# Modulation sums folded on DVE, squares of three norms pre-added by GpSimd, decay rates and the output operand moved into the merge

## The edit

It has five parts. (1) At the end of a modulation group DVE reduces each half's 1024 values in runs of 32 with a 32 x 32 turn of the result (`ada_fold`), and TensorE sums the partitions in four products of 32 columns (`fold_quarters`). (2) For three norms (after out, after the feed-forward, after the second output projection) GpSimd adds the squares of the first 13 tiles into `sum_t`, and TensorE takes that sum and the last three tiles. (3) GpSimd's modulation loads are interleaved with these adds. (4) The decay rates are computed in two parts at merge steps 7 and 10. (5) Three of the four pieces of the output projection's operand are split at merge step 15, and TensorE no longer waits for the last merge step before it starts on the output projection.

```diff
+POOLED = 13
+        fold_t = sb("fold_t", [P, P])
+        sum_t = sb("sum_t", [P, 2, T])
...
-                    if beat is not None and (beat + j) % BEATS == 0:
-                        ada_sums(2 + (beat + j) // BEATS)
+                    if beat == 0 and j == 5:
+                        ada_sums(2)
+                    if beat is not None and (beat + j) % BEATS == BEATS - 1:
+                        ada_sums(3 + (beat + j) // BEATS)
...
-            def double_sums(base):
+            def double_sums(base, n):
 
                 def add(k):
+                    if k < POOLED:
+                        return None
+                    if k == POOLED:
+                        pe.wait_ge(S["part"], n)
+                        mm(ps[:, 6, 0:T], ones[:, :], sum_t[:, 0, :], True, False)
+                        mm(ps[:, 5, 0:T], ones[:, :], sum_t[:, 1, :], True, False)
                     pe.wait_ge(S["sq"], base + 2 * k + 2)
-                    mm(ps[:, 6, 0:T], ones[:, :], tmp[:, k, :], k == 0, k == DC - 1)
-                    return mm(ps[:, 5, 0:T], ones[:, :], acts[:, k, :], k == 0, k == DC - 1)
+                    mm(ps[:, 6, 0:T], ones[:, :], tmp[:, k, :], False, k == DC - 1)
+                    return mm(ps[:, 5, 0:T], ones[:, :], acts[:, k, :], False, k == DC - 1)
...
+            def fold_quarters(h0, n, first, last):
+
+                rows = fold_t[:, 32 * h0:32 * (h0 + n)].rearrange("p (j r) -> p r j", r=4)
+                for r in range(4):
+                    m = mm(ps[32 * r:32 * r + 32, 7, 8 * h0:8 * (h0 + n)], cst("fold"), rows[:, r, :], first, last)
+                return m
+
             def ada_sums(g):
 
-                pe.wait_ge(S["ada"], 64 * (g + 1) - len(ON_PE))
+                pe.wait_ge(S["adaf"], g + 2)
                 pe.wait_ge(S["adacol"], g)
-                for h in range(HALVES):
-                    for b in range(8):
-                        m = mm(ps[:, 7, 8 * h + b:8 * h + b + 1], a_acc[:, h, b * P:(b + 1) * P], ones[:, 0:1],
-                               True, True)
-                m.then_inc(S["adaps"], 1)
+                fold_quarters(0, HALVES, True, True).then_inc(S["adaps"], 1)
...
             wait_freed(pe, GRP["out"] - 2)
-            wait_freed(pe, GRP["out"] - 1)
...
+                if n == 15:
+                    for j in range(3):
+                        merged_high(j)
                 split_to(base + 6 + AHEAD)
-            wait_freed(act, GRP["out"] - 1)
-            for j in range(4):
-                s = slice(4 * j, 4 * j + 4)
-                nc.scalar.activation(opa_hi[:, s, :], tmp[:, s, :], ACT.Copy).then_inc(S["nh"], 1)
+            merged_high(3)
...
+            def add_square(base, k, both):
+
+                step = 2 if both else 1
+                if k == 0:
+                    return
+                pool.wait_ge(S["sq"], base + step * k + step)
+                for x in range(step):
+                    src = tmp if x == 0 else acts
+                    ins = TT(sum_t[:, x, :], src[:, 0, :] if k == 1 else sum_t[:, x, :], src[:, k, :], ALU.add)
...
+            def ada_fold(h0, n, steps):
+
+                dve.wait_ge(S["ada"], steps)
+                for h in range(h0, h0 + n):
+                    m = V.tensor_reduce(fold_t[:, 32 * h:32 * h + 32], a_acc[:, h, :].rearrange("p (b x) -> p b x", x=32),
+                                        AX.X, ALU.add, apply_transpose=True)
+                m.then_inc(S["adaf"], 1)
+
             def on_beat(b):
 
                 g, at = 3 + b // BEATS, b % BEATS
-                if at == 1:
+                if b == 0:
+                    ada_fold(0, HALVES, 64 * g - len(ON_PE))
+                if b == 6 or b and at == 0:
                     ada_cols(g - 1)
                 first, last = beat_ada(at)
                 ada_steps(64 * g + first, 64 * g + last)
+                if at == BEATS - 3:
+                    ada_fold(0, HALVES, 64 * (g + 1) - len(ON_PE))
...
+            norm_rows(beside_norm)
             ada_steps(48, 64)
+            ada_fold(2, 2, BY_DVE)
...
+                if n == 1:
+                    ada_fold(0, HALVES, 128 - len(ON_PE))
+                if n in (7, 10):
+                    decay_rates(0 if n == 7 else 1)
+                if n == 15:
+                    operand_lo(0, 3)
...
-            link(TS(nl, col("lru_lam_2", 0, 8), -1.0, None, ALU.mult))
...
-            operand_lo(tmp)
+            operand_lo(3, 4)
```

More of the change, by code:

```diff
@@ L285 @@
 CON_N = (("ident", P), ("swap", P), ("rope_cos", T), ("rope_sin", T), ("causal", 3 * P), ("cmp_add", 2 * 16),
-         ("cmp_mul", 2 * 16), ("bucket", 384), ("iota16", 16))
+         ("cmp_mul", 2 * 16), ("bucket", 384), ("iota16", 16), ("fold", 32))
 def _consts():
@@ L301 @@
 SEMS = """
-small xload rload bload land0 land1 land2 land3 land4 land5 aland0 aland1 aland2 aland3 aland4 aland5 bland0 bland1 bland2 bland3 hi lo panel freed_a freed_d init sigc csl ada adan
+small xload rload bload land0 land1 land2 land3 land4 land5 aland0 aland1 aland2 aland3 aland4 aland5 bland0 bland1 bland2 bland3 hi lo panel freed_a freed_d init sigc csl ada adan adaf part
 adaps adacol sq ss mean rs nt nh op chain_v chain_p chain_a par ang sin bf ab k0 k0c bt btc cs cx vmm wdone prod
@@ L355, in constants @@
     put("iota16", np.broadcast_to(np.arange(16, dtype=np.float32), (P, 16)))
+    put("fold", np.tile(np.eye(32, dtype=np.float32), (4, 1)))
     return out
@@ L655, in linear, with plain_sums @@
                     sums(groups - 1).then_inc(S["ss"], 1)
-            def plain_sums(base):
+            def plain_sums(base, n):
                 def add(k):
+                    if k < POOLED:
[3 more added lines that the diff above has]
+                        mm(ps[:, 6, 0:T], ones[:, :], sum_t[:, 0, :], True, False)
                     pe.wait_ge(S["sq"], base + k + 1)
-                    return mm(ps[:, 6, 0:T], ones[:, :], tmp[:, k, :], k == 0, k == DC - 1)
+                    return mm(ps[:, 6, 0:T], ones[:, :], tmp[:, k, :], False, k == DC - 1)
@@ L663, in plain_sums @@
                 return add
-            def double_sums(base):
+            def double_sums(base, n):
                 def add(k):
+                    if k < POOLED:
+                        return None
+                    if k == POOLED:
+                        pe.wait_ge(S["part"], n)
+                        mm(ps[:, 6, 0:T], ones[:, :], sum_t[:, 0, :], True, False)
+                        mm(ps[:, 5, 0:T], ones[:, :], sum_t[:, 1, :], True, False)
                     pe.wait_ge(S["sq"], base + 2 * k + 2)
-                    mm(ps[:, 6, 0:T], ones[:, :], tmp[:, k, :], k == 0, k == DC - 1)
-                    return mm(ps[:, 5, 0:T], ones[:, :], acts[:, k, :], k == 0, k == DC - 1)
-                return add
+                    mm(ps[:, 6, 0:T], ones[:, :], tmp[:, k, :], False, k == DC - 1)
+                    return mm(ps[:, 5, 0:T], ones[:, :], acts[:, k, :], False, k == DC - 1)
+                return add
@@ L723, in direct_steps @@
                         m.then_inc(S["adan"], 1)
[L725 to L732, removed]
             mm(ps[:, 7, 0:32], ident, stat[:, 0, :], True, False)
@@ L738, in _ @@
             direct_steps(8, 44)
-            pair_sums(0, STEPS[31][1] if 31 not in ON_PE else STEPS[30][1])
+            pe.wait_ge(S["adaf"], 1)
+            fold_quarters(0, 2, False, False)
             direct_steps(44, 64)
-            pair_sums(2, BY_DVE).then_inc(S["adaps"], 1)
+            pe.wait_ge(S["adaf"], 2)
+            fold_quarters(2, 2, False, True).then_inc(S["adaps"], 1)
             def turn_b(j):
@@ L930, in _ @@
             wait_freed(pe, GRP["out"] - 2)
-            wait_freed(pe, GRP["out"] - 1)
-            linear(PAN["out"], GRP["out"], opa, ready=("op", 16, 4), beat=0, swapped=True, sums=plain_sums(4),
+            linear(PAN["out"], GRP["out"], opa, ready=("op", 16, 4), beat=0, swapped=True, sums=plain_sums(4, 1),
                    both=opa_both)
@@ L937, in _ @@
                 linear(PAN["ff"] + 64 * q + 32, GRP[f"ff2_{q}"], opb, ready=("hid", 16 * q, 1),
-                       beat=32 + 32 * q, sums=double_sums(20) if q == 3 else None, both=opb_both)
-            ada_sums(5)
+                       beat=32 + 32 * q, sums=double_sums(20, 2) if q == 3 else None, both=opb_both)
             linear(PAN["xr"], GRP["in2"], opa, 8, ready=("op", 28, 2), swapped=True)
@@ L1127, in _ @@
             m.then_inc(S["yss"], 1)
-            linear(PAN["out2"], GRP["out2"], opb, ready=("yop", 0, 2), swapped=True, sums=plain_sums(52),
+            linear(PAN["out2"], GRP["out2"], opb, ready=("yop", 0, 2), swapped=True, sums=plain_sums(52, 3),
                    both=opb_both)
@@ L1392, in _, with merged_high @@
             take_probs(7)
+            def merged_high(j):
+                wait_freed(act, GRP["merge"] + 4 * j + 3)
+                s = slice(4 * j, 4 * j + 4)
```

(66 more changed lines are left out.)

## The program it belongs to

```python
# first block
mod = silu(c) @ w_ada + b_ada                      # 6 x 2048 values
h = rms_norm(x, norm_mix_g) * (1 + sc1) + sh1
ga, gb, ... = split(h @ w_in)
merged = sigmoid(ga) * (y_ssm @ w_proj_ssm) + sigmoid(gb) * (y_att @ w_proj_attn)
x = x + g1 * (merged @ w_out)
h2 = rms_norm(x, norm_mlp_g) * (1 + sc2) + sh2
x = x + g2 * (square(relu(h2 @ w_ff1)) @ w_ff2)
x = rms_norm(x, norm_final_g)
# second block
mod = silu(c_2) @ ada_w_2 + ada_b_2                # another 6 x 2048 values
x = x + gt1 * hybrid_mixer(rms_norm(x, ...) ...)   # recurrent part uses softplus(-lru_lam): the decay rates
x = x + gt2 * peer_ffn(rms_norm(x, ...) ...)       # 2 x 128 gathered rows of 2048 for every token
```

## Baseline

| | |
|---|---|
| time, median of three runs | 3496.19 us (3488.05 to 3501.41) |
| profiled execution | 3496.19 us is the median; the span of the profiled one is 3494.1 us |
| busy in the span | PE 2382.4 us (68%), DVE 2875.2 us (82%), ACT 1009.5 us (29%), POOL 1259.2 us (36%) |
| chain that ended last | PE 52%, DVE 18%, POOL 15%, DMA 9% |
| stretch 1150 to 1500 us (feed-forward) | PE 350.00 us busy of 350, DVE 286.06, ACT 165.96, POOL 43.30; DMA share 0.85 |
| stretch 2300 us to the end (gathers) | DMA 9 tenths or more in every slice |

### Its profile

One profiled execution on the slowest core, in us unless ns is written; L12 is line 12 of the kernel. 1 busy time (PEld: TensorE's weight loads), 2 busy tenths in 40 slices (PEclk: granted clock), 3 DMA queues, 4 the chain that ended last, 5 costly groups with the idle time before them and its releaser, 6 DMA issues.

```text
span 3494.1 us, 38094 instructions
## 1 busy us (share of the span) xinstructions
PE 2382.4 (68%) x14750; PEld 2035.6 (58%) x14750; DVE 2875.2 (82%) x3467; ACT 1009.5 (29%) x1529; POOL 1259.2 (36%) x975
## 2 busy tenths in 40 slices
PE   8869999989899999999989899300044430003444
PEld 7859999988788888888989779200011110001111
DVE  7698867867886886887777857899999999998777
ACT  1404433434644544453565545100000000000000
POOL 6351101101110110110000000468866788887663
PEclk7779999989999999999999999655567665556777
DMA  9517968868796996896454245899999999999998
GB/s 362 211 25 284 343 241 297 328 242 286 263 324 242 325 326 240 316 324 210 157 170 133 83 159 188 326 383 427 427 427 427 407 427 425 427 427 427 427 427 346
DMA packets 223692, 1069.00 MB, mean 306 GB/s; under 512 B 24344, under 2 KB 30488, under 8 KB 157592
## 3 DMA queue, kind: packets, MB, share of 16 engines
q0 software_dynamic: 119808, 704.70, 50.6%
q1 hardware_dynamic: 103704, 361.87, 29.0%
HBM read 1062.80 MB, written 3.67 MB: 305 GB/s over the span
## 4 chain that ended last, share of the span: by engine, by line
PE 52%; DVE 18%; POOL 15%; DMA 9%; issue 4%; ACT 2%; DVEq 0%; SPq 0%; ACTq 0%
PE ps L593 52%; POOL wide L1734 6%; DMA wide<-in_up,idx_t 5%; DVE acts L2611 5%; POOL wide_b L1734 4%; POOL raws L1734 3%; DMA wide_b<-in_up,idx_t 2%; DVE wide L2539 1%; POOL a_acc L1734 1%; DMA a_raws<-in_ada 1%; DVE a_raws L2468 1%; DVE a_acc L1774 1%; DMA raws<-in_up,idx_t 1%; DVE a_raws L2465 1%; ACT acts L1274 1%
## 5 line engine op out<-in xcount | busy, mean ns | idle before, releaser
L593 PE MATMUL ps<-opa_both,w_hi 128*128 128x256 f32 (+1 forms) x5024 | 1153.8, 318 | 44.1 <-DVE opa_both L1833 23.9
L1750 DVE TENSOR_TENSOR raws_r<-raws,w_hi 128x1024 fp32r<-128x1024 f32 x607 | 729.2, 1224 | 286.0 <-ACT w_hi L1213 281.8
L593 PEld LDWEIGHTS ps<-opa_both,w_hi 128*128 128x128 f32 x5024 | 832.4, 194 | 107.2 <-issue 41.3
L593 PE MATMUL ps<-opa_both,raws_r 128*128 128x256 f32 x3152 | 883.4, 284 | 0.0
L1213 ACT ACTIVATE w_hi<-raws 128x1024 fp32r<-128x1024 f32 x607 | 637.8, 1057 | 710.8 <-PE ps L593 440.8
L593 PEld LDWEIGHTS ps<-opa_both,raws_r 128*128 128x128 f32 x3152 | 609.5, 193 | 7.4
L1649 POOL DMA_DIRECT2D a_raws<-in_ada x320 | 169.2, 529 | 1183.3 <-DVE a_acc L1774 925.8
L593 PE MATMUL ps<-opb_both,w_hi 128*128 128x512 f32 (+1 forms) x1952 | 578.3, 361 | 4.8 <-DVE opb_both L2434 4.8
L593 PE MATMUL ps<-opb_both,raws_r 128*128 128x256 f32 x1616 | 442.3, 282 | 0.0
L1774 DVE SCALAR_TENSOR_TENSOR a_acc<-a_raws,csil,a_acc 128x1024 f32<-128x1024 f32 x317 | 400.9, 1297 | 15.1 <-DMA a_raws<-in_ada 15.0
L593 PEld LDWEIGHTS ps<-opb_both,w_hi 128*128 128x128 f32 x1952 | 343.4, 190 | 57.2 <-DVE opb_both L2434 5.7
(11 more groups left out here) (438 smaller groups left out, 3411.1 us busy)
## 6 DMA issues: line engine op xcount, KB each, us to landing
raws<-in_w SPq DMA_DIRECT2D x607, 512.0 KB, 4.6
a_raws<-in_ada POOLq DMA_DIRECT2D x320, 512.0 KB, 5.8
a_raws<-in_ada SPq DMA_DIRECT2D x28, 512.0 KB, 8.5
raws<-in_ada SPq DMA_DIRECT2D x24, 512.0 KB, 9.5
acts<-in_ada SPq DMA_DIRECT2D x12, 512.0 KB, 7.8
x_res<-in_xT SPq DMA_DIRECT2D x1, 2048.0 KB, 12.6
out<-x_res SPq DMA_DIRECT2D x2, 1024.0 KB, 24.2
wide<-in_up,idx_t POOLq DMA_INDIRECT x109, 25.9
```

Source lines behind the costliest of these rows:

```text
L593: return nc.tensor.matmul(out, lhs, rhs, start=start, stop=stop)
L1750: TT(w_lo[p % RAW].rearrange("p b n -> p (b n)"), raw[p % RAW], w_hi[p % HI][:, :, :].rearrange("p b n -> p (b n)").bitcast(F32), ALU.subt ...
```

## Timing with the edit

Faster: a run takes 1.7% less time than it did.

The changed kernel takes 3436.56 us (median of four, 3433.67 to 3446.34), the kernel before in the same runs 3498.8 us. The ratio is 0.9829, 95% interval 0.9807 to 0.985: 62 us, or 1.7%, faster. The execution that was profiled took 3446.34 us, the longest of the four, so its trace shows less of the gain than the median.

A forecast was written before the change was run, and what follows sets the result against it. TensorE was taken to set the pace from the merge to the end of the matmul stages; gains of 45, 25, 8 and 4 us make 82, minus 8 for contention gives 74 us: 3422 us, range 3400 to 3455.

The forecast's parts named there:

- the modulation sums: Five modulation groups: each group's 64 records become eight, 52.1 us of TensorE fall to about 6.5, a gain of 45 us.
- GpSimd's adds: 48 adds slow DVE by perhaps 20 us; some 8 us shows in out and the last feed-forward part.
- The gather stage: Behind the matmul stages: starts earlier by what TensorE work taken out there saves; no change of its length was forecast.
- Squares: Three norms: 48 of 72 fp32 products of ones (12, 24 and 12) go, at 0.53 us each, a gain of 25 us.
- The output operand: Between merge and out: TensorE's 9.3 us wait shrinks, three quarters of the operand being ready before the last merge step; gain 8 us.
- The start: Before the first operand: two DVE reductions of 1.2 us and a few products replace 7.0 us of sums; gain 4 us.

## Afterwards

### Why the prediction was right, and where not

The time, 3436.6 us, lay in the range of 3400 to 3455, 15 us above the forecast of 3422. The main cause of the gain was as forecast: in the kernel before TensorE was busy without a break through merge and feed-forward, and work taken off it there came off the time. The largest part is the modulation sums: with their fold on DVE alone the query weights start 46.7 us earlier in the trace, and with the whole change 71.3, where 74 had been forecast. That the sum came so near is in part luck, since its terms missed in both directions: measured where they arise they gave 49, 16, 13 and 0 us for a forecast of 45, 25, 8 and 4. From the 78 that these make about 7 were lost again elsewhere, close to the 8 that the forecast took off for GpSimd's adds, but not at its place: 2.7 of them in the merge, before GpSimd's adds begin.

**The gather stage, the step that failed.** The argument said that the stage behind the matmuls starts earlier by what TensorE saves, and put nothing for its length. It did start 64 us earlier, and then took 14.4 us longer (1297.0 instead of 1282.6 us from the ninth gather to the end), with the same instructions. The two new tiles and the wider constants move all later tiles by 2,688 bytes, which is not a multiple of 256, and the rows then arrive at 422 GB/s instead of 427. The kernel before with nothing but this move took 1.0058 of its time, with 1296.8 us in that stretch; the changed kernel with 128 unused bytes more, so that the move is a multiple of 256, took 3420.0 us, with 1281.3 us there. The argument looked only at what the change does, not at where its tiles put the others.

**Modulation sums, a forecast of 45 us for five groups.** They gave 48.9 us, but from four: 12.9, 14.0, 10.1 and 11.9 with the fold alone. Each group cost more than its products, which last 8.8 to 11.3 us, since TensorE's clock had fallen to 1.2 GHz at them and stayed there for the first panel products behind them (0.79 and 0.68 granted over 16 us around two groups, 1.00 with the fold). The fifth gave nothing: its 10.7 us had stood inside a wait for the norm's root and operand on DVE, which is 13.5 us long without them. With that group alone done by the products again the kernel took 3432.4 us, no slower. The total was right by two errors that cancel.

**Squares, a forecast of 25 us.** Against the changed kernel with all squares back on TensorE they gave 15.7 (4.6, 7.2 and 3.9 at the three norms). The term was priced too high, at 0.53 us a product, the group's busy time by its count; in the timeline two such products put off the next work by 0.67 us, 0.33 each.

**The output operand, a forecast of 8 us.** With the decay rates and the operand put back behind the merge, the stretch from the last merge panels into the output projection was 13.0 us longer: the wait of 10.3 us, and a low clock behind it that the forecast had left out. The whole kernel took 3445.9 us so, only 9 us more, since the changed kernel loses 2.7 us earlier in the merge, which is gone with the move undone; it is also gone with the squares back on TensorE, and its cause stays open.

**The start, a forecast of 4 us.** The products of the first panel did start 3.3 us earlier, but only 0.3 was left four panels later, and at the first merge panel (there 0.0 to 2.2 in the other traces with this part). TensorE waited 2.0 us for the next piece of the operand, and its clock stayed at 1.2 GHz until 129.4 us (128.3 before), so that the products that began earlier ran at the lower level.

**GpSimd's adds, a forecast of 8 us lost.** The contention is there (a DVE subtraction of 1298 ns instead of 1220 in the stage behind the merge, adds of 1.4 us instead of 0.73 at the least), but in that stage TensorE's waits do not grow by it: one wait of 1.7 us for DVE's low panels between 700 and 960 us, 1.5 before.

**The key scores.** In the profiled execution 7.3 us more went into the scores that pick the rows to gather, because the clock fell to 1.2 GHz in that stretch (0.87 granted over those 55.3 us, 1.00 over 48.0 before). This is no effect of the change in general: with the tiles at their old places, and with the last group alone put back, the same stretch took 48.06 us, as before.

### What to carry to other kernels

When a change adds or widens a tile, look at where all later tiles land: here a stage bound by DMA lost 1.1% far from the change, and a pad that made the move a multiple of 256 bytes gave it back. Price removed matmuls by the distance from their first start to the start of the next work, not by their busy time, and count a removal only where the engine is not waiting just behind it anyway. Work that sits in another engine's wait is free there; moved to the engine that is waited for, it costs.

### What the runs showed of the hardware

- Gathered rows moved at 427 GB/s into tiles at their old places, and into the same tiles 2,816 bytes (eleven times 256) further on; 2,688 bytes (ten and a half times 256) further on they moved at 422, with the DMA share at 1.01 in all: 14 us on 1283.
- In the kernel before TensorE's clock fell to 1.2 GHz at the groups of one-column products (0.68 and 0.79 of full speed over 16 us around two of them), although TensorE was busy all the time; with the fold it stayed at 1.00 there.
- Whether the clock fell at the key scores changed from one trace to the next: that stretch took between 48.06 and 55.36 us in nine traces, without order by what was changed. What decides it stays open.
- DVE's reduction with a turned result, 128x1024 to 128x32, took 1.20 us, as long as a subtraction of the same width (1.22).
